# Hybrid attention, gMLP and expert block: order and splitting of the first loads, and part of one modulation sum on TensorE

### Which function is being tuned?

```python
c_act = silu(c)
mod = c_act @ w_ada + b_ada                 # 1024 x 6144 weights
sh1, sc1, gt1, sh2, sc2, gt2 = split(mod, 6)
h = rmsnorm(x, g_pre_mix) * (1 + sc1) + sh1  # x: 256 tokens x 1024
proj = h @ w_in                              # q, k, v, then z (1024 columns) for the gMLP
y_a = chunk_attention(q, k, v, rel_bias)
y_b = spatial_gating(z, ...)
gates = sigmoid(h @ w_gate + b_gate)
merged = g_a * (y_a @ w_branch_a) + g_b * (y_b @ w_branch_b)
x = x + gt1 * rmsnorm(merged @ w_out, g_post_mix)
h = rmsnorm(x, g_pre_ffn) * (1 + sc2) + sh2
x = x + gt2 * rmsnorm(top_4_of_32_experts(h), g_post_ffn)
```

### Which lines change?

x is loaded ahead of the first scale page. The pages of scale, shift, q and k land in parts by rows, each part with its own signal; q was split by columns before, and q and k are now summed for rows 0 to 3 of all four column tiles first, then for rows 4 to 7. Of the second scale page VectorE adds block 0 alone; TensorE multiplies blocks 1 to 3 by silu(c) itself, with products of one column into the same accumulator. The ring slot of that page is given back after TensorE's sums. The spins are 8 and 3 where they were 2 and 6, and 3 are added after q. Hunks that only declare signals are left out.

```diff
--- before.py
+++ after.py
@@ -53,6 +53,10 @@
     PAGES += [("pe", "gate", _n, 0), ("dve", "ada", 4 + _n // 2, _n % 2)]
 PAGES += [("pe", "ba", 0, 0), ("pe", "bb", 0, 0), ("pe", "wo", 0, 0), ("pe", "wo", 1, 0)]
 IN_COL = {"q": 0, "k": AW, "v": 2 * AW, "u": 3 * AW, "vv": 4 * AW}
+
+
+HALVES, TAIL = ((0, 2), (2, 4)), ((0, 2), (2, 3), (3, 4))
+PARTS = {0: HALVES, 1: TAIL, 2: ((0, 4), (4, 8)), 3: HALVES, 4: TAIL, 5: ((0, 4), (4, 8))}
 
 
 FIXED = 4
@@ -325,6 +330,15 @@
         def page_landed(eng, n):
             eng.wait_ge(s_page[n % RING], 16 * (n // RING + 1))
 
+        def rows_landed(eng, n, k):
+
+            cuts = PARTS.get(n, ((0, KD),))
+            i = [i for i, (lo, hi) in enumerate(cuts) if lo <= k < hi][0]
+            if i < len(cuts) - 1:
+                eng.wait_ge(s_part_in[n][i], 16)
+            else:
+                page_landed(eng, n)
+
         def page_free(eng, n):
             signal, count = consumed(n)
             eng.wait_ge({"dve_page": s_dve_page, "branch": s_br, "wo": s_wo, "proj": s_proj}[signal], count)
@@ -346,7 +360,6 @@
                 if n == 0:
                     sp.dma_start(c_rows, c.rearrange("a (k p) -> (a k) p", p=P)).then_inc(s_c, 16)
                     sp.dma_start(brow[:, P - 1:BW], rel_rev[0]).then_inc(s_brow, 16)
-                if n == 1:
                     sp.dma_start(x_sb, x_v).then_inc(s_x, 16)
                 if n == 7:
                     sp.dma_start(ws, w_spatial[0].rearrange("g t s -> t g s")).then_inc(s_ws, 16)
@@ -388,17 +401,13 @@
                 if n - RING == page_of("q"):
                     sp.wait_ge(s_qfix, 1)
                 src = page_src(n)
-                if n == page_of("ada", 1, 1):
-                    sp.dma_start(page(n)[:, 0:2 * D].rearrange("p (k n) -> p k n", k=2),
-                                 src[:, 0:2, :]).then_inc(s_split, 16)
-                    sp.dma_start(page(n)[:, 2 * D:4 * D].rearrange("p (k n) -> p k n", k=2),
-                                 src[:, 2:4, :]).then_inc(s_page[n], 16)
-                    continue
-                if n == page_of("q"):
-                    for half, signal in enumerate((s_qsplit, s_page[n])):
-                        cols = slice(half * TOK, (half + 1) * TOK)
-                        sp.dma_start(page(n).rearrange("p (k n) -> p k n", k=KD)[:, :, cols],
-                                     src[:, :, cols]).then_inc(signal, 16)
+                if n - RING == page_of("ada", 1, 1):
+                    sp.wait_ge(s_colsum, 2)
+                if n in PARTS:
+                    cols = D if PAGES[n][1] == "ada" else AW
+                    for (lo, hi), signal in zip(PARTS[n], s_part_in[n] + [s_page[n % RING]]):
+                        sp.dma_start(page(n % RING)[:, lo * cols:hi * cols].rearrange("p (k n) -> p k n", k=hi - lo),
+                                     src[:, lo:hi, :]).then_inc(signal, 16)
                     continue
                 sp.dma_start(page(n % RING).rearrange("p (k n) -> p k n", k=src.shape[1]),
                              src).then_inc(s_page[n % RING], 16)
@@ -789,8 +798,7 @@
                 pg = page_of("ada", n, half)
                 for k in ks:
                     kk = 4 * half + k
-                    if k == ks[0]:
-                        page_landed(dve, pg)
+                    rows_landed(dve, pg, k)
                     if kk == 0:
                         link(v.tensor_scalar(acc[:, n % 2, :], page_k(pg, k), c_act[:, kk:kk + 1], None, ALU.mult))
                         for h in range(2 if n >= 2 else 0):
@@ -821,30 +829,16 @@
             def flat2(ap):
                 return ap.rearrange("p b n -> p (b n)")
 
+            dve.wait_ge(s_ssx, 1)
+            v.reciprocal(rstd[:, 0:2], rms[:, 0:2]).then_inc(s_xr, 1)
             page_sum(1, 0, range(4))
+            last = page_of("ada", 1, 1)
+            rows_landed(dve, last, 0)
+            v.scalar_tensor_tensor(out=acc[:, 1, :], in0=page_k(last, 0), scalar=c_act[:, 4:5], in1=acc[:, 1, :],
+                                   op0=ALU.mult, op1=ALU.add).then_inc(s_dve_page, 1)
             dve.wait_ge(s_colT, 1)
             v.tensor_copy(bg_col, pp[:, 1, 0:2 * KD])
             v.tensor_copy(mix_gain, pp[:, 1, 2 * KD:3 * KD]).then_inc(s_cols, 1)
-            last = page_of("ada", 1, 1)
-            for k in range(4):
-                if k == 0:
-                    dve.wait_ge(s_split, 16)
-                if k == 1:
-                    dve.wait_ge(s_ssx, 1)
-                    v.reciprocal(rstd[:, 0:2], rms[:, 0:2]).then_inc(s_xr, 1)
-                if k == 2:
-                    page_landed(dve, last)
-                for c_half in range(2):
-                    cols = slice(c_half * 512, c_half * 512 + 512)
-                    ins = v.scalar_tensor_tensor(out=acc[:, 1, cols], in0=page_k(last, k)[:, cols],
-                                                 scalar=c_act[:, 4 + k:5 + k], in1=acc[:, 1, cols],
-                                                 op0=ALU.mult, op1=ALU.add)
-                    if k < 3:
-                        link(ins)
-                    elif c_half == 0:
-                        ins.then_inc(s_acc, 1)
-                    else:
-                        ins.then_inc(s_dve_page, 1)
             dve.wait_ge(s_cols, 1)
             for c_half in range(2):
                 ks = slice(4 * c_half, 4 * c_half + 4)
@@ -1199,22 +1193,37 @@
             pe.wait_ge(s_cact, 1)
             pe.wait_ge(s_const, 3)
 
-            def spin(n):
+            def spin(n, b=0, first=0):
                 for _ in range(n):
-                    t_.matmul(pp[:, 0, :], ident[:].bitcast(BF16)[:, 0:P], iota[:].bitcast(BF16), start=True, stop=True,
-                              skip_group_check=True)
-
-            spin(2)
+                    t_.matmul(pp[:, b, first:], ident[:].bitcast(BF16)[:, 0:P], iota[:].bitcast(BF16)[:, first:],
+                              start=(first == 0), stop=True, skip_group_check=True)
+
+            def direct_sums(k, c_half):
+
+                for j in range(4):
+                    at = (4 * c_half + j) * P
+                    mm = t_.matmul(pp[:, 3 - c_half, 4 + j:5 + j], page_k(page_of("ada", 1, 1), k)[:, at:at + P],
+                                   c_act[:, 4 + k:5 + k], start=False, stop=False, skip_group_check=True)
+                return mm
+
+            spin(8)
             for t in range(TT):
                 pe.wait_ge(s_xhat, t + 1)
                 for k in range(KD):
                     mm = t_.transpose(xT_bank(k)[:, t * P:(t + 1) * P], x_hat[:, t, k * P:(k + 1) * P], ident[:])
             mm.then_inc(s_xT, 1)
-            spin(6)
-            pe.wait_ge(s_acc, 1)
-            column_sums(1, 0).then_inc(s_colsum, 1)
+            spin(3)
+            pe.wait_ge(s_cact, 2)
+            for k in (1, 2):
+                rows_landed(pe, page_of("ada", 1, 1), k)
+                for c_half in range(2):
+                    direct_sums(k, c_half)
             pe.wait_ge(s_dve_page, 2)
-            column_sums(1, 1).then_inc(s_colsum, 1)
+            for c_half in range(2):
+                column_sums(1, c_half)
+            rows_landed(pe, page_of("ada", 1, 1), 3)
+            for c_half in range(2):
+                direct_sums(3, c_half).then_inc(s_colsum, 1)
             pe.wait_ge(s_cols, 1)
 
             def modulation_sum(n):
@@ -1227,26 +1236,33 @@
 
             def page_T(name):
                 pg = page_of(name)
-                if name == "q":
-                    pe.wait_ge(s_qsplit, 16)
-                else:
+                if pg not in PARTS:
                     page_landed(pe, pg)
-                for b in range(2):
-                    if name == "q" and b:
-                        page_landed(pe, pg)
-                    ps = next_bank()
-                    for i in range(2):
-                        m = 2 * b + i
-                        for k in range(KD):
-                            if name in ("q", "k") and m == 0:
-                                later = name == "k"
-                                if k in (4, 5):
-                                    pe.wait_ge(s_hTv, 2 * later + k - 3)
-                                else:
-                                    pe.wait_ge(s_hTa, 6 * later + (k + 1 if k < 4 else k - 1))
-                            mm = t_.matmul(ps[:, i * TOK:(i + 1) * TOK], page_k(pg, k)[:, m * P:(m + 1) * P],
-                                           hT[:, k, :], start=(k == 0), stop=(k == KD - 1))
-                    mm.then_inc(s_proj, 1)
+                    for b in range(2):
+                        ps = next_bank()
+                        for i in range(2):
+                            m = 2 * b + i
+                            for k in range(KD):
+                                mm = t_.matmul(ps[:, i * TOK:(i + 1) * TOK], page_k(pg, k)[:, m * P:(m + 1) * P],
+                                               hT[:, k, :], start=(k == 0), stop=(k == KD - 1))
```

(24 more changed lines are left out.)

### What did one profiled run look like?

How to read it: one execution, slowest core, us unless ns; L and a number is a source line. 1 busy time by engine, 2 the same in 40 slices (tenths; PEclk the granted TensorE clock), 3 DMA queues, 4 the chain that set the end, 5 groups by cost and what they waited for, 6 DMA issues and landing times.

```text
span 1182.6 us, 21683 instructions
## 1 busy us (share of the span) xinstructions
PE 1021.1 (86%) x8300; PEld 506.5 (43%) x8301; DVE 294.9 (25%) x813; ACT 179.9 (15%) x453; POOL 31.7 (3%) x54
## 2 busy tenths in 40 slices
PE   4999999977886999899979997999799979696966
PEld 4847887433342343334333433343335333333333
DVE  4636664241120121112111211121111211111112
ACT  3213340221110111101110111011111111010002
POOL 1001002110000000000000000000000000000000
PEclk9999999978898999999989998999899989898989
DMA  9899925989999979999999999999999999999996
GB/s 351 324 383 378 338 109 225 423 344 413 424 425 425 422 299 425 425 425 425 425 426 426 426 426 425 426 420 426 426 426 407 426 427 426 425 425 426 426 425 252
DMA packets 61485, 464.91 MB, mean 393 GB/s; under 512 B 5901, under 2 KB 10061, under 8 KB 28569
## 3 DMA queue, kind: packets, MB, share of 16 engines
q1 hardware_dynamic: 60736, 462.47, 94.8%
q0 software_dynamic: 336, 1.07, 0.3%
q10 hardware_dynamic: 392, 1.09, 0.2%
HBM read 462.50 MB, written 2.11 MB: 393 GB/s over the span
## 4 chain that ended last, share of the span: by engine, by line
PE 66%; DMA 21%; DVE 5%; issue 4%; ACT 2%; SPq 1%; POOL 0%; DVEq 0%; ACTq 0%
PE pp L1539 24%; DMA arena<-in_w_down_dram 18%; PE pp L1570 14%; PE pp L1325 5%; PE pp L1503 4%; PE pp L1247 2%; PE pp L1338 2%; PE pp L1257 2%; PE po L1400 2%; PE po L1484 2%; PE pp L1512 2%; DMA gain<-gain_dram 2%; DMA arena<-in_w_ada_dram 1%; PE pp L1518 1%; ACT work L720 1%
## 5 line engine op out<-in xcount | busy, mean ns | idle before, releaser
L1539 PE MATMUL pp<-arena,work 128*32 128x256 f32 (+1 forms) x3840 | 373.9, 445 | 20.1 <-ACT work L720 20.1
L1570 PE MATMUL pp<-arena,work 128*32 128x256 f32 (+1 forms) x1920 | 203.6, 466 | 86.8 <-issue 86.8
L1539 PEld LDWEIGHTS pp<-arena,work 128*32 128x32 f32 (+1 forms) x3840 | 166.7, 117 | 211.1 <-issue 125.9
L1570 PEld LDWEIGHTS pp<-arena,work 128*32 128x32 f32 (+1 forms) x1920 | 83.3, 124 | 188.0 <-issue 169.9
L1091 DVE TENSOR_SCALAR work<-pp 128x128 f32<-128x128 f32 (+1 forms) x74 | 25.0, 338 | 402.6 <-PE pp L1539 402.6
L723 ACT ACTIVATE work<-work 128x128 f32<-128x128 f32 (+1 forms) x74 | 25.9, 350 | 403.0 <-DVE work L1091 403.0
L1085 DVE COPY work<-pp 128x256 f32<-128x256 f32 (+1 forms) x37 | 19.5, 526 | 255.4 <-PE pp L1503 255.4
L1503 PE MATMUL pp<-h_sb,work 128*32 128x256 f32 (+1 forms) x480 | 68.1, 467 | 16.1 <-issue 11.2
L1484 PE MATMUL po<-work 64*128 64x512 f32 x304 | 75.5, 615 | 1.2 <-ACT work L739 1.2
L1325 PE MATMUL pp<-arena 128*128 128x256 f32 x256 | 57.1, 382 | 0.0
L804 DVE SCALAR_TENSOR_TENSOR h_sb<-arena,small,h_sb 128x1024 f32<-128x1024 f32 x38 | 49.5, 1303 | 11.1 <-DMA arena<-in_w_ada_dram 9.9
(11 more groups left out here) (224 smaller groups left out, 621.4 us busy)
## 6 DMA issues: line engine op xcount, KB each, us to landing
arena<-in_w_gate_up_dram SPq DMA_DIRECT2D x128, 2048.0 KB, 29.5
arena<-in_w_down_dram SPq DMA_DIRECT2D x32, 2048.0 KB, 34.4
arena<-in_w_down_dram SPq DMA_DIRECT2D x64, 1024.0 KB, 21.6
arena<-in_w_ada_dram SPq DMA_DIRECT2D x11, 2048.0 KB, 14.4
arena<-in_w_in_dram SPq DMA_DIRECT2D x4, 2048.0 KB, 19.6
arena<-in_w_gate_dram SPq DMA_DIRECT2D x4, 2048.0 KB, 13.3
arena<-in_w_out_dram SPq DMA_DIRECT2D x2, 2048.0 KB, 10.1
arena<-in_w_ada_dram SPq DMA_DIRECT2D x2, 1024.0 KB, 13.1
```

Source lines behind the costliest of these rows:

```text
L1539: mm = t_.matmul(pp[j * m:(j + 1) * m, UP[hh], 0:w].rearrange("p (s f) -> p s f", s=2), hgT[:, at:at + m], gu_w[slot][:, k, :, r * PAIR:(r ...
L1570: mm = t_.matmul(pp[j * m:(j + 1) * m, UP[0], 0:w], actT[:, at:at + m], wd[:, j * w:(j + 1) * w], start=(n == 0), stop=(n == KD - 1))
```

### How long did it take before?

| what | value |
|---|---|
| time, median of 3 runs | 1184.08 us (1183.39 to 1184.24) |
| span of the profiled execution | 1182.6 us |
| TensorE matmuls busy | 1021.1 us, 86% |
| VectorE busy | 294.9 us, 25% |
| ScalarE busy | 179.9 us, 15% |
| transfers | 464.91 MB, mean 393 GB/s |

### What did the forecast say?

TensorE, almost without a gap up to 200 us, was taken to bound the opening. An earlier k start (0.4 us) and shorter k (1.7 us) gave 2.1 us, weighed down to 1.8: 1182.3 us, range 1180.6 to 1184.7.

### Did it help?

The kernel needs nearly the same time, 0.18% more.

The medians are 1187.06 us after and 1184.24 us before, 13 executions each. Each side holds one disturbed execution; over the others the ratio is 1.0018, with a 95% interval of 1.0011 to 1.0025. The forecast was 1182.3 us in a range up to 1184.7.

The account below looks back on a forecast made before the run.

Parts of the forecast that it names:

- an opening shorter by some time starts the expert stage that much earlier: Up to 200 us the chain of waits stays on TensorE, so time saved in the opening reaches the expert stage in full.
- q starts 0.4 us earlier: Ahead of q on TensorE: 64 one-column records take 7.8 us from about 16.5 us, ending near 24; q gains 0.4 us.
- a fall ahead of q would cost 1.7 us: Counter-case: the long run of one-column products may let the clock fall ahead of q, giving 1.7 us back.
- its gain of 2.1 us: Opening, q through k: k starting about 0.4 us earlier and 1.7 us saved within k, together 2.1 us if both hold.
- k starts 0.4 us earlier: Ahead of k: VectorE ends near 36.2, the 0.8 us wait goes, 0.7 us of fillers replace it; k about 0.4 us earlier.
- k keeps the full clock by the fillers: Within k: with fillers and no wait the clock should hold as it did for q, saving 1.7 us of 15.73 us.
- The strongest way to the other side: Clock falls ahead of q and k, longer filling delays q half a microsecond: about 1186.5 us; slower had chance 0.08.

### Why was the prediction wrong?

The main cause of the measured loss is this: three of the four blocks of the second scale page were moved from VectorE to TensorE, as 48 more records of products of one column that stand directly between the transposes and q. With these sums alone put back on VectorE, the loads and q's row order of the change kept and fillers (products whose result nobody reads) where TensorE then waited, the kernel ran at 0.9994 of before (0.9986 to 1.0003) where the change ran at 1.0018 (1.0011 to 1.0025). With the loads of the change alone, and none of its sums, it ran at 0.9997. So the loads are innocent, and the loss comes with the sums.

**That an opening shorter by some time starts the expert stage that much earlier: right for several microseconds, not fine enough for one.** Over eight traces the output projection began anywhere from 201.8 to 210.9 us, and what followed took 978.5 to 981.0 us. Neither the expert stage nor the stream of weights swallows a shift of the opening. But those 2.5 us are as much as the measured loss, and in the change's own trace 0.92 us gained in the opening were outweighed by 1.3 us lost behind it.

**That q starts 0.4 us earlier: right in one execution by luck, and priced at the wrong clock.** The forecast took 64 records of one-column products at the 1.95 us for 16 that the trace before showed, 7.8 us, starting at about 16.5 us. In the profiled execution of the change, its fastest, they took 9.23 us (3.70, 1.98, 3.55), because the granted clock fell to 0.50 inside them, and q still began 0.41 us earlier since the transposes were done sooner than reckoned and the products began at 14.82: two errors that cancelled. In another execution of the same instructions up to q's end (the run that differed by four more fillers after q) they took 11.1 us and q began 1.4 us later than before. This is the step that failed: the price of a one-column product, 16 records at 1.95 us, holds at the higher clock and is 3.55 us at the lower, and a long run of such products is itself what TensorE was doing when the clock fell. That these products alone bring the fall is not shown: with the sums back on VectorE the clock fell too, later, under q (0.67 granted from 22 to 24 us). Nor would the higher clock have won anything: 7.8 us from 14.82 on bring q to about 22.6 us (an estimate), and with the sums on VectorE it began at 22.43.

**That a fall ahead of q would cost 1.7 us: seen as a possibility, weighed too lightly, and taken as one fixed price.** The forecast took 0.3 us off its gain of 2.1 us for it; the clock fell ahead of q in the traces of all four kernels with the sums on TensorE. In the fastest execution of the change q took 15.69 us in place of 14.05, 1.64 us as reckoned. In the other it took 17.11 us, with the clock at 0.50 to 0.55 until about 32 us, and q ended 3.2 us later than in the fastest and 4.4 us later than before. The price differs by execution, and the forecast, read from one trace, had no term for that. The Trainium skill, in "TensorE: Matmul & The Clock Gate", Part 1, says that activity releases a throttle that is the default state, and that one kernel can run a different number of its first products at the lower clock from run to run. The traces agree: the clock rose at 13.3 us in the one execution and at 11.2 us in the other, and the same 16 records of the transposes took 2.92 and 1.91 us.

**That k starts 0.4 us earlier: wrong.** It started 0.73 us later, at 41.83, because of q's 1.64 us. VectorE had finished its sums of the shift at 36.85, ahead of q's end at 39.33, as forecast; the wait was gone, but it was no longer the last thing to arrive. With the loads of the change alone, where q kept 14.05 us, k did start 0.94 us earlier.

**That k keeps the full clock by the fillers: right in the number by luck, wrong in the reason.** k took 14.08 us instead of 15.73. But with the same three fillers put into the kernel before, k took 15.77 us, with TensorE busy for every one of the 3.00 us up to 41.10 and the clock granted 0.82 and 0.70 in the stretches behind. So the clock falls at k without the wait of 0.8 us as well. In the five traces where the clock was low at q's start or within 0.3 us of it and rose under q, it held through k, and in the three where it had been high through q, it fell at k. All five had fillers after q, so whether these were needed there is not shown; by themselves they did not hold the clock. The same page of the Trainium skill, in "HAM oscillation", puts a falling clock down to gaps in which TensorE stands idle. The traces differ, and they decide here: in the kernel before with the fillers TensorE stood idle for 0.25 of the 17.8 us from the start of q to the fall, and in the change for none of the 5.3 us of column products ahead of it.

**The range and the chances: too sure.** The strongest way to the other side that the forecast named, the clock falling both ahead of q and at k, was put at 1186.5 us, with a chance of 0.08 for slower by over 0.2%. The time came out near there, but by another way: k held the clock in both traces with the change's opening, and in the slower one q alone ended 4.4 us later than before. The ratio of 1.0018 still lies within 0.2%, to which 0.65 was given; the side and the size were wrong.

What stays open: no execution from the middle of the change's 13 was traced. That its typical opening lies between the two traced ones is inferred from the second, from the spread of the kernel with the longer filler (1184.31 to 1190.01 us) and from the time that came back with the sums on VectorE. The kernels with the sums on TensorE also took 979.9 to 981.0 us behind the start of the output projection, the others 978.5 to 979.7. In the change's own trace that is one slower stream of weights (742.6 us against 741.2 to 741.9). In the other three it lies between the start of the output projection and the start of that stream: 223.5 to 224.6 us, against 222.2 to 222.7 in the traces of the change, of the kernel before, of the loads alone and of the sums back on VectorE. The kernel before with the fillers, which has no sums on TensorE, took 223.1 us there, so this does not go with the sums alone; from 200 to 426 us the granted clock was 0.89 to 0.91 in the four slower ones and 0.91 to 0.92 in the others. Its cause stays open.

### What carries over to other kernels?

Work taken off one engine must be priced on the engine that receives it, at the clock that this work leaves it with: 16 one-column records cost 1.95 us or 3.55 us here, and they come just before the dense work that pays for a fallen clock again. An engine that looks slow (VectorE, 1.3 us a block) can still be the right place if the other one is next on the path: x first, the reciprocal ahead, loads by rows and fillers, with the sums left on VectorE, began q 1.2 us before the change did. When the profiled execution is the fastest of its kernel, compare its opening with a second trace of the same instructions before explaining the median from it.

### What did the runs show of the hardware that was not expected?

- TensorE shown as busy without a break does not keep its clock: it fell inside an unbroken run of one-column products (4.40 us busy of 4.40, granted 0.79 and 0.54), and at the start of k after 3.00 busy us of 3.00 and a wait of 0.25 us (granted 0.82 and 0.70).
- Two dense fillers of 512 columns behind every eight one-column records did not hold it: granted 0.53 in the stretch from 17.6 to 22 us.
- The same instructions from the start, in two executions, ended q at 39.33 and 42.54 us.
- The stream of the experts' weights, 741 us long, varied by 1.4 us between eight executions that moved the same 464.91 MB in all.
